# P turned by transposing DMAs behind the exponentials, in place of TensorE turns and VectorE copies

## The edit

ScalarE issues one `dma_start_transpose` for each step, from P (128 x 640) straight to PT (128 x 5 x 128) in SBUF. The turns on TensorE and the copies on VectorE are gone. PT has three buffers in place of two, `pair` one in place of two. ScalarE's exp waits for the transpose three steps before it, its transpose for the exp and for the V products three steps before. PSUM bank 3 goes to the pool of the other products. In the list the V products of step i - 3 now stand ahead of the other products of step i.

```diff
@@ -168,6 +168,11 @@
             o.append(("S", t, i))
         if i < n:
             o.append(("soft", t, i))
+            o.append(("T", t, i))
+        if 3 <= i < n + 3:
+            o.append(("pv", t, i - 3))
+            if (i - 3) % 8 == 7:
+                o.append(("norm", t, (i - 3) // 8))
         while left and (given < total * (i + 1) / steps or i >= steps - 1):
             item = left[0]
             if item[0] in ("k", "q") and item[2] >= (i + 1) // 8:
@@ -176,12 +181,6 @@
                 break
             o.append(left.pop(0))
             given += cost(item)
-        if 2 <= i < n + 2:
-            o.append(("T", t, i - 2))
-        if 3 <= i < n + 3:
-            o.append(("pv", t, i - 3))
-            if (i - 3) % 8 == 7:
-                o.append(("norm", t, (i - 3) // 8))
         if i >= 4 and (i - 4) % 8 == 7:
             o.append(("tc", t, (i - 4) // 8))
     return o, left
@@ -302,6 +301,13 @@
     return 2 * (i // 8) + i % 2, i % 8 // 2
 
 
+def before_step(t, i):
+
+    if i >= 3:
+        return t, i - 3
+    return (t - 1, 63 - (63 - i) % 3) if t > 1 else None
+
+
 def last_step(h):
     return 8 * (h // 2) + 6 + h % 2
 
@@ -477,7 +483,7 @@
 
 EARLY_TURN, EARLY_PRE, EARLY_ADA = (0, 1, 2, 3), (4,), (5, 6, 7)
 TURN0, MAIN0 = (0, 1), (2, 3, 4, 5, 6, 7)
-TURN1, PV1, MAIN1 = (3,), (4,), (5, 6, 7)
+PV1, MAIN1 = (4,), (3, 5, 6, 7)
 
 
 class Program:
@@ -542,10 +548,10 @@
         self.bias = sb("bias", [128, NBIAS, 640], F32, at=at + 8192)
         at += 8192 + NBIAS * 2560
         self.P = sb("P", [128, 3, 640], BF16, at=at)
-        self.PT = sb("PT", [128, 2, 640], BF16, at=at + 3840)
-        self.z = sb("z", [128, 2, 640], F32, at=at + 3840 + 2560)
-        self.pair = sb("pair", [128, 2, 512], BF16, at=at + 3840 + 2560 + 5120)
-        self.tres0 = sb("tres0", [128, NB, 512], F32, at=at + 3840 + 2560 + 5120 + 2048)
+        self.PT = sb("PT", [128, 3, 5, 128], BF16, at=at + 3840)
+        self.z = sb("z", [128, 2, 640], F32, at=at + 7680)
+        self.pair = sb("pair", [128, 512], BF16, at=at + 12800)
+        self.tres0 = sb("tres0", [128, NB, 512], F32, at=at + 13824)
 
         a0 = self.top
         self.act = sb("act", [128, JC, NT], BF16)
@@ -628,7 +634,7 @@
         self.x_new = c("x_new")
         self.v_done = c("v_done")
         self.z_done = c("z_done")
-        self.PT_done = c("PT_done")
+        self.PT_in = [c("PT_in%d" % i, 16) for i in range(3)]
         self.sum_inv = c("sum_inv")
         self.norm_done = c("norm_done")
 
@@ -699,8 +705,6 @@
             return [(self.v_done, key[1:])]
         if kind == "S":
             return [(self.z_done, (key[1], key[2] + 1))]
-        if kind == "T":
-            return [(self.PT_done, key[1:])]
         if kind == "tc":
             return [(self.ctx_done, key[1:])]
         return [(self.norm_done, key[1:])]
@@ -862,14 +866,6 @@
                     ins.then_inc(mm.sem, mm.add(item + ("shared",)))
             ins.then_inc(mm.sem, mm.add(item))
 
-        def turn_p(item):
-            _, t, i = item
-            w.wait_ge(self.exp_done, (t, i))
-            bank = bank_of(item, TURN1)
-            for j in range(5):
-                ins = e.transpose(out=self.psb(bank)[:, j * 128:(j + 1) * 128], in_=self.P[:, i % 3, j * 128:(j + 1) * 128], identity=self.ident[:])
-            ins.then_inc(mm.sem, mm.add(item))
-
         def values(item):
             _, t, i = item
             h, qb = step_of(i)
@@ -877,12 +873,12 @@
                 bank_of(("pv", t, i // 8), PV1)
             if i == 0:
                 w.wait_ge(self.v_done, (t, NB - 1, 1))
-            w.wait_ge(self.PT_done, (t, i))
+            w.wait_ge(self.PT_in[i % 3], (t, i))
             c0 = (2 * qb + h % 2) * 64
             for j in range(5):
                 kb = qb + j
                 rhs = self.V[:, (t - 1) % 2 if kb < NB else t % 2, kb % NB, h * 64:(h + 1) * 64]
-                ins = e.matmul(ps[:, PV1[0], c0:c0 + 64], lhsT=self.PT[:, i % 2, j * 128:(j + 1) * 128], rhs=rhs, start=(j == 0), stop=(j == 4))
+                ins = e.matmul(ps[:, PV1[0], c0:c0 + 64], lhsT=self.PT[:, i % 3, j, :], rhs=rhs, start=(j == 0), stop=(j == 4))
             ins.then_inc(mm.sem, mm.add(item))
 
         def turn_ctx(item):
@@ -890,7 +886,7 @@
             w.wait_ge(self.norm_done, (t, hp))
             bank = bank_of(item, MAIN1)
             for qb in range(NB):
-                ins = e.transpose(out=self.psb(bank)[:, qb * 128:(qb + 1) * 128], in_=self.pair[:, hp % 2, qb * 128:(qb + 1) * 128], identity=self.ident[:])
+                ins = e.transpose(out=self.psb(bank)[:, qb * 128:(qb + 1) * 128], in_=self.pair[:, qb * 128:(qb + 1) * 128], identity=self.ident[:])
             ins.then_inc(mm.sem, mm.add(item))
 
         w.wait_ge(self.consts, "all")
@@ -919,8 +915,6 @@
                 v(item, main)
             elif kind == "S":
                 scores(item)
-            elif kind == "T":
-                turn_p(item)
             elif kind == "pv":
                 values(item)
             elif kind == "tc":
@@ -1024,11 +1018,19 @@
         def exp(item):
             _, t, i = item
             h, qb = step_of(i)
-            if i >= 3:
-                w.wait_ge(mm, ("T", t, i - 3))
+            if before_step(t, i):
+                w.wait_ge(self.PT_in[i % 3], before_step(t, i))
             w.wait_ge(self.z_done, (t, i))
             e.activation(out=self.P[:, i % 3, :], in_=self.z[:, i % 2, :], func=AF.Exp, bias=self.st(96 + i % 3), scale=-1.0,
                          accum_out=self.st(104 + 8 * (h // 2 % 2) + 2 * qb + h % 2)).then_inc(self.exp_done.sem, self.exp_done.add((t, i)))
+
+        def turn_p(item):
+
+            _, t, i = item
+            w.wait_ge(self.exp_done, (t, i))
+            if before_step(t, i):
+                w.wait_ge(mm, ("pv",) + before_step(t, i))
+            e.dma_start_transpose(out=self.PT[:, i % 3, :, :], in_=self.P[:, i % 3, :]).then_inc(self.PT_in[i % 3].sem, self.PT_in[i % 3].add((t, i)))
 
         def ctx(item):
             _, t, hp = item
@@ -1071,6 +1073,8 @@
                 kq(item)
             elif kind == "soft":
                 exp(item)
+            elif kind == "T":
+                turn_p(item)
             elif kind == "tc":
                 ctx(item)
 
@@ -1241,13 +1245,6 @@
             e.tensor_tensor_reduce(out=self.z[:, i % 2, :], in0=self.scores(t, i), in1=self.bias[:, s, :], scale=-1.0, scalar=3.0e38,
                                    op0=ALU.add, op1=ALU.min, accum_out=self.st(96 + i % 3)).then_inc(self.z_done.sem, self.z_done.add((t, i)))
 
-        def copy_pT(item):
-            _, t, i = item
-            w.wait_ge(mm, item)
-            if i >= 2:
-                w.wait_ge(mm, ("pv", t, i - 2))
-            e.tensor_copy(out=self.PT[:, i % 2, :], in_=self.psb(bank[item])[:, 0:640]).then_inc(self.PT_done.sem, self.PT_done.add((t, i)))
-
         def norm(item):
             _, t, hp = item
             c = 104 + 8 * (hp % 2)
@@ -1255,9 +1252,9 @@
             e.reciprocal(out=self.st(c + 16, 8), in_=self.st(c, 8)).then_inc(self.sum_inv.sem, self.sum_inv.add((t, hp)))
             w.wait_ge(self.sum_inv, (t, hp))
             w.wait_ge(mm, ("pv", t, 8 * hp + 7))
-            if hp >= 2:
-                w.wait_ge(mm, ("tc", t, hp - 2))
-            e.tensor_tensor(out=self.pair[:, hp % 2, :].rearrange("p (h d) -> p h d", d=64), in0=ps[:, PV1[0], :].rearrange("p (h d) -> p h d", d=64),
+            if hp:
+                w.wait_ge(mm, ("tc", t, hp - 1))
+            e.tensor_tensor(out=self.pair[:].rearrange("p (h d) -> p h d", d=64), in0=ps[:, PV1[0], :].rearrange("p (h d) -> p h d", d=64),
                             in1=self.st(c + 16, 8).unsqueeze(2).to_broadcast([128, 8, 64]), op=ALU.mult).then_inc(
                 self.norm_done.sem, self.norm_done.add((t, hp)))
 
@@ -1298,8 +1295,6 @@
                 v(item)
             elif kind == "soft":
                 top(item)
-            elif kind == "T":
-                copy_pT(item)
             elif kind == "norm":
                 norm(item)
```

## The program it belongs to

```python
scores = jnp.einsum("bqhd,bkhd->bhqk", qc, kb).astype(jnp.float32) + bias[None]
valid = key_slot >= (LEFT_CHUNKS - n) * CHUNK
scores = jnp.where(valid[None, None, None, :], scores, NEG_INF)
p = jax.nn.softmax(scores, axis=-1).astype(vb.dtype)
return jnp.einsum("bhqk,bkhd->bqhd", p, vb)
...
g, u = jnp.split(h @ w_gate_up, 2, axis=-1)
return (jax.nn.silu(g) * u) @ w_down
```

## The kernel as it stood

| | before |
|---|---|
| time, median of 3 runs | 1959.69 us (1946.52 to 2065.5) |
| the profiled execution | 1949.11 us, span of its slowest core 1947.3 us |
| TensorE matmuls busy | 1845.7 us (95%) |
| VectorE busy | 969.3 us (50%) |
| ScalarE busy | 814.4 us (42%) |
| share of TensorE in the chain that ended last | 86% |
| granted clock of the cores | 0.985 to 0.993 |

### Profiler output for the unedited kernel

One profiled execution on the slowest core, in us unless ns is written; L12 is line 12 of the kernel. 1 busy time (PEld: TensorE's weight loads), 2 busy tenths in 40 slices (PEclk: granted clock), 3 DMA queues, 4 the chain that ended last, 5 costly groups with the idle time before them and its releaser, 6 DMA issues.

```text
span 1947.3 us, 30295 instructions; the slowest of 8 cores (1935.5 to 1947.3 us)
## 1 busy us (share of the span) xinstructions
PE 1845.7 (95%) x12000; PEld 934.9 (48%) x12224; DVE 969.3 (50%) x1884; ACT 814.4 (42%) x1575; POOL 192.7 (10%) x410
## 2 busy tenths in 40 slices
PE   1899999899999999999999999999999999999998
PEld 1444444444444444444555454555455554554443
DVE  0466656433333333311675545755477546775432
ACT  3444554322322223244454354655545536443411
POOL 2002112101111110001010110000200002000100
PEclk8999999999999999999999899999999999999999
DMA  9967999956767679458579798433675347542841
GB/s 167 205 139 148 238 187 199 198 145 141 119 130 142 118 171 218 109 200 169 115 156 148 193 277 212 163 104 137 234 254 174 136 150 258 182 138 93 292 168 70
DMA packets 79044, 330.84 MB, mean 170 GB/s; under 512 B 8500, under 2 KB 8502, under 8 KB 60984
## 3 DMA queue, kind: packets, MB, share of 16 engines
q1 hardware_dynamic: 54440, 235.05, 36.2%
q0 software_dynamic: 24464, 93.85, 31.0%
HBM read 384.97 MB, written 63.44 MB: 230 GB/s over the span
## 4 chain that ended last, share of the span: by engine, by line
PE 86%; DMA 7%; DVE 2%; ACT 2%; issue 2%; POOL 0%; SPq 0%; another core or an unknown queue 0%; DVEq 0%; ACTq 0%; POOLq 0%
PE ps L779 48%; PE ps L813 23%; PE ps L858 4%; PE ps L834 4%; PE ps L870 3%; DMA slot<-wunits 2%; PE ps L885 2%; DMA x<-x 2%; DMA x<-xe 1%; PE ps L772 1%; DMA x<-xa 1%; DMA x<-wunits 1%; ACT hT L972 1%; PE ps L741 1%; PE ps L860 1%
## 5 line engine op out<-in xcount | busy, mean ns | idle before, releaser
L779 PE MATMUL ps<-hT,slot 128*128 128x512 bf16 x4366 | 1004.5, 382 | 33.7 <-DMA slot<-wunits 9.6
L779 PEld LDWEIGHTS ps<-hT,slot 128*128 128x128 bf16 x4512 | 426.8, 98 | 523.6 <-issue 36.0
L813 PE MATMUL ps<-slot,act 128*128 128x512 bf16 x1783 | 412.1, 383 | 7.3 <-DVE tres L1211 2.1
L1030 ACT ACTIVATE P<-z,stats 128x640 bf16<-128x640 f32 x256 | 212.0, 828 | 336.2 <-DVE stats L1241 276.8
L813 PEld LDWEIGHTS ps<-slot,act 128*128 128x128 bf16 x1840 | 176.0, 99 | 207.8 <-issue 10.5
L1012 ACT ACTIVATE th<-ps 128x512 f32<-128x512 f32 x198 | 116.7, 589 | 294.6 <-PE ps L779 283.7
L1211 DVE TENSOR_TENSOR tres<-ps,G 128x512 f32<-128x512 f32 x144 | 99.4, 691 | 274.1 <-ACT junk L1002 240.7
L1164 DVE SCALAR_TENSOR_TENSOR th<-th,ps 128x512 f32<-128x512 f32 x198 | 135.6, 685 | 194.1 <-ACT th L1012 193.8
L1241 DVE CUSTOM_DVE_ANT_0 z<-ps,bias 128x640 f32<-128x640 f32 x256 | 209.0, 817 | 40.0 <-PE ps L858 22.1
L1249 DVE COPY PT<-ps 128x640 bf16<-128x640 bf16 x256 | 124.5, 486 | 118.3 <-PE ps L870 117.9
L1002 ACT ACTIVATE junk<-ps 128x512 bf16<-128x512 f32 x144 | 85.8, 596 | 232.2 <-PE ps L813 227.6
(11 more groups left out here) (81 smaller groups left out, 1167.5 us busy)
## 6 DMA issues: line engine op xcount, KB each, us to landing
slot<-wbf SPq DMA_DIRECT2D x96, 1024.0 KB, 7.4
x<-x SPq DMA_DIRECT2D x139, 512.0 KB, 5.7
slot<-wunits POOLq DMA_DIRECT2D x44, 1024.0 KB, 17.7
wbf<-wlater POOLq DMA_DIRECT2D x23, 1024.0 KB, 15.3
bias<-bias_t SPq DMA_DIRECT2D x64, 320.0 KB, 4.8
x<-xa SPq DMA_DIRECT2D x28, 512.0 KB, 10.1
x<-wunits POOLq DMA_DIRECT2D x24, 512.0 KB, 8.0
slot<-wunits POOLq DMA_DIRECT2D x12, 768.0 KB, 42.0
```

The lines of the kernel that those rows point to most:

```text
L779: ins = e.matmul(ps[:, bank, :], lhsT=W[:, kc, c0:c0 + 128], rhs=hT[:, kc, :], start=(kc == 0), stop=(kc == KC - 1))
L813: ins = e.matmul(ps[:, bank, :], lhsT=lhsT, rhs=W[:, j - j0, :], start=(j == 0), stop=(j == last - 1))
L1030: e.activation(out=self.P[:, i % 3, :], in_=self.z[:, i % 2, :], func=AF.Exp, bias=self.st(96 + i % 3), scale=-1.0, accum_out=self.st(104 ...
```

## Forecast, written ahead of the run

TensorE was taken to set the pace in the attention stretch: 1959.7 - 72 = 1888 us without the turns. With transposes issued by ScalarE, a step of about 3.8 us, 120 us more, gave 2080 us; range 1885 to 2420 us.

## Measured

New time over old: 1.152, so slower.

The changed kernel took 2257.16 us (median of 4 runs, 2247.11 to 2405.4), the kernel before, measured beside it, 1961.88 us: ratio 1.152, 95% interval 1.146 to 1.159, clearly slower.

What follows compares the result with a forecast made beforehand.

Steps and rivals of the forecast that it cites:

- the direction: Whole kernel: slower with chance 0.60, within 2% 0.13, faster 0.27.
- the two dangers: Attention stretch: ScalarE held at each issue while PSUM banks wait; P in small pieces sharing DMA engines with megabyte weight loads.
- the gain: Attention stretch: five turns of P leave TensorE's chain in each of 256 steps, 0.28 us each step, 72 us saved.
- a step of 3.8 us: Attention stretch: expected place between the cases, 0.47 us more for each of 256 steps, 120 us more, 2080 us.
- an issue under 1.3 us: ScalarE, about 1.7 us of a step free: only a hold over about 1.3 us makes it bound a 2.9 us step.
- a landing of some 4.8 us: Transposing DMAs, priced by no row: nearest DMA, 320 KB of bias, lands after 4.8 us.
- three buffers hide the latency: P and PT: three buffers, so up to three steps of latency can be hidden if the transposes overlap.
- The forecast's other case: Transposes go one after another at 4.8 us: a step takes 4.8 us, kernel 371 us more, about 2330 us.
- The best case, 1888 us: Transposes cheap as plain DMAs, issued in a few tenths of a microsecond, landing within two steps: turns' time simply saved.

## Looking back

### Why the prediction was wrong in size

**The main cause.** The change made the kernel 15.2% slower because every transpose goes through two shared things. The larger is the DMA engines, where it queues with the weight loads: with these loads cut to a few columns the changed kernel was only 2.9% slower than the kernel before, while the same cut in the kernel before changed nothing (ratio 0.999). So 12.3 points, about 239 us of 1945, come with the loads. In the trace they show as late landings, and as longer holds of ScalarE (373 us in sum with full loads, 318 with light ones); no run parts these two. The smaller is ScalarE's queue, which each issue holds for 1.2 us: unread transposes added to the kernel before, with light loads and prompt landings, cost 6.3%, 123 us. The changed kernel with light loads, which has them in place of the turns, stands at 2.9%, so the exchange gives back 66 us. That 239 + 123 - 66 comes to the measured loss (2257.16 - 1961.88 = 295 us) is no check, as all three are differences of the same ratios. The kernels compared also differ in the order of the list, which alone cost nothing (ratio 1.0005, with the turns on TensorE), and in bias and `pair` buffers, which were not run alone.

**Right: the direction, and the two dangers.** The forecast named ScalarE held at the issue, and small pieces sharing the engines with megabyte loads. Both are there.

**Near, in part by luck: the gain.** 256 turns of 0.28 us on the chain, 72 us, were forecast to be saved; the runs give 66 net. But this is a sum of waits that changed places. With unread transposes and light loads TensorE waited 63 us for the bank that VectorE's copies free. In the changed kernel with light loads it waited 68 us for z, 25 for transposes and 20 for `pair` in their place. Whether taking away VectorE's copies gives anything by itself, no run tested. The landing's median, 4.6 us with 4.8 taken from the load of a bias, is luck too: it is 2.6 us with the engines free, and the rest is queueing.

**Wrong: the size, a step of 3.8 us.** The prediction added 0.47 us net to a step, 120 us in all. A step took 4.54 us, 1.19 us more than before. The term failed in two ways. First, an issue under 1.3 us was taken to be nearly hidden, since the average of ScalarE's and TensorE's times in a step still fitted. (A step of 3.35 us without turns of 0.28 is 3.07 us and not 2.9, which moves this limit to 1.4.) With light loads a hold was 1.26 us in the mean (322 us for 256), under the limit, and cost 123 us all the same. Engines in one fixed order do not meet averages: exp, hold and tanh follow one another, and scores wait for z and z for the exp. With full loads a hold took 1.46 us in the mean and up to 8.2. Second, a landing of some 4.8 us was set against three steps of slack, about 10 us, as if the median decided. The landings reached from 2.6 to 21.7 us, 42 of 256 over 10 us, and TensorE waited in only 62 places, 4.3 us in the mean, for the tail of that spread.

**Wrong: that three buffers hide the latency.** The prediction let them hide three steps if the transposes overlap. They landed strictly in the order of issue, and 68 of the 120 that took over 5 us had been issued over 1.2 us before the one ahead had landed, so one that the loads hold up makes those behind it late. The forecast's other case, one after another at 4.8 us each and 2330 us, is nearer to the measured time, but not for its reason: three transposes issued within 6.4 us landed within 1.4 us, at the end of a wait of 17 to 22 us. A late landing is then met by the V product on TensorE or by the exp that wants the buffer of P back on ScalarE, and each holds up all that stands behind it. With a fourth buffer and one step more of distance TensorE's wait for PT fell from 269 to 120 us, but the kernel only to 1.115 of the time before. With unread transposes added to the kernel before at full loads, so that TensorE waited for no landing, it still took 2207.69 us, as ScalarE's exp waited for landings for 120 us in its place.

**Not foreseen: the clock.** After waits of many microseconds the granted clock fell. Over the attention stretch it was 0.86 against 0.99, and TensorE was busy for 25 us more with 72 us less to do. An estimate from one row: 4512 products at 399 ns in place of 382 are 77 us. This is a part of the costs above, not one beside them, as the runs measure whole times.

**The other side.** The best case, 1888 us, needed issues of a few tenths of a microsecond, and landings within two steps. With light loads the second was nearly met (9 of 256 over 5 us, 9.8 at most) and the first not, and the kernel took 2007 us.

### What to carry to other kernels

Work taken from the engine that sets the pace helped here less than what replaced it cost in the other engines' fixed order: 1.2 us of queue time in each step of a half idle ScalarE cost 6.3% here. These small DMAs landed by the tail of what else was on the DMA engines and in their own queue, not by their own size: compare the worst landings in the trace, and not the median, with the slack in steps. To find out which it is, cut the other traffic to nearly nothing and keep its semaphores, with the same cut in the kernel before as a control.

### What the runs showed of the hardware

A transposing DMA of 128 x 640 bf16 between two SBUF tiles held the queue of its issuing engine for 1.20 to 1.22 us in the median, up to 8.2 us with loads and transposes outstanding; SyncE's plain issues in the attention stretch of the same trace took 0.33 us in the median (0.32 to 1.42). The sum of the 256 holds was 373 us with full loads and 318 us with light ones.

It was cut into 672 packets and landed 2.6 us after the issue where the engines were free. The transposes landed in the order of issue. The chain before had 0.28 us for the five blocks on TensorE. The Trainium skill, "VectorE: DVE Perf Modes", The three transpose paths, gives 390 ns for a block of 128 x 128 on TensorE and 1309 ns for one by DMA; the order of the two agrees with this case's trace, and for five blocks at once the trace's 2.6 us is less than five times the page's figure (6.5 us, an estimate from it).

The landing's median fell from 4.6 to 2.6 us and its maximum from 21.7 to 9.8 when the loads of the other queues were cut. The Trainium skill, "DMA: Bandwidth & Descriptors", Rules for kernel authors, says that DMAs issued from different engines run on the same 16 DMA engines and interleave; these numbers agree.

TensorE's clock fell while it stood and stayed low for its next work. Windows of the changed kernel around a wait of 6.5 us for a late transpose, which ended at 1609.2 (us, then busy us and instructions of PE, PEld, DVE, ACT, POOL, granted clock, DMA share, GB/s):

```profile
1596.00:1600.00 4.00, 3.39 (x20) 1.34 (x18) 1.41 (x4) 0.99 (x4) 0.86 (x2) 1.00 1.04 276
...
1602.50:1609.20 6.70, 0.27 (x3) 0.04 (x2) 4.19 (x8) 1.27 (x3) 0.00 (x0) 0.73 1.01 266
1609.50:1612.50 3.00, 3.00 (x12) 1.04 (x9) 0.00 (x0) 0.92 (x2) 0.00 (x0) 0.53 1.15 307
```

It went from the 2.4 GHz level to nearly all of the time at 1.2 GHz in the 3 us after the wait, in which the engine was fully busy and its products took 0.46 us each (six in 2.75 us); in the kernel before, kept busy, 0.24 us (seven in 1.67 us).
